# The context's token group first instead of last in layer 0's mixer

### What does this kernel compute?

```python
for l in range(DEPTH):
    update_ctx = l < DEPTH - 1
    ...
    h = rms_norm(x, g_pre_mix[l]) * (1.0 + sc1) + sh1
    hc = rms_norm(ctx, g_pre_mix[l]) * (1.0 + sc1c) + sh1c
    y, yc = token_mixer(h, hc, w_in[l], sink[l], w_conf_dw[l], b_conf_dw[l], conf_ln_g[l],
                        conf_ln_b[l], w_sc_dw[l], g_group[l], w_out[l], cos, sin, update_ctx)
    x = x + gt1 * rms_norm(y, g_post_mix[l])
    h = rms_norm(x, g_pre_ffn[l]) * (1.0 + sc2) + sh2
    x = x + gt2 * rms_norm(conv_ffn(h, w_up[l], w_ffn_dw[l], w_down[l]), g_post_ffn[l])
    if update_ctx:
        ctx = ctx + gt1c * rms_norm(yc, g_post_mix[l])
        hc = rms_norm(ctx, g_pre_ffn[l]) * (1.0 + sc2c) + sh2c
        ctx = ctx + gt2c * rms_norm(conv_ffn(hc, w_up[l], w_ffn_dw[l], w_down[l]), g_post_ffn[l])
```

### What was edited?

TILES gives the order of the mixer's groups: in layer 0 the context's group 4 first and then 0 to 3, in layer 1 as before. Everything that asked for "the last group" asks for TILES[l][-1], now group 3 in layer 0, and the Z buffer of a group goes by its place in the order and no longer by T % 2. The small square buffers (TMPB) of a pair of channels are now both awaited and taken before the first of the two steps. LAG and six entries of RANK have new numbers, which hold for both layers. The core of the diff; the hunks left out make the same replacement in the program of each engine.

```diff
--- before.py
+++ after.py
@@ -112,6 +112,9 @@
     return packs + [(b[1], b[2]) for b in bins]
 
 
+TILES = [[4, 0, 1, 2, 3], [0, 1, 2, 3]]
+
+
 def width(pack):
     return sum(e[2] for e in pack[0])
 
@@ -136,7 +139,7 @@
     return ta, tb, segs, width
 
 
-LAG = {"PE": 0.3232, "ACT": 0.202, "DVE": 0.1919, "POOL": 0.2525, "SP": 0.202}
+LAG = {"PE": 0.3588, "ACT": 0.2242, "DVE": 0.213, "POOL": 0.2803, "SP": 0.2242}
 
 
 def pe(cols):
@@ -152,9 +155,9 @@
 
 
 LATE = ("win", 0, 0, 7)
-RANK = {"ht": 0.0, "rope": 0.0, "conf norm": 0.1, "values": 0.0, "exps": 0.0, "residual": 0.12, "norm": -0.12, "finish": -0.14,
-        "tail ht": -0.18, "transposes": 0.0, "scores": 0.0, "conf": -0.01, "short": 0.28, "tail": -0.08, "late": -0.46,
-        "next": 0.1, "up": 0.48, "gated": 0.53}
+RANK = {"ht": 0.0, "rope": 0.0, "conf norm": 0.1, "values": 0.0, "exps": 0.0, "residual": -0.11, "norm": -0.13,
+        "finish": -0.14, "tail ht": -0.14, "transposes": 0.0, "scores": 0.0, "conf": -0.01, "short": 0.28, "tail": -0.08,
+        "late": -1.0, "next": 0.1, "up": 0.53, "gated": 0.24}
 
 
 def packed(gid):
@@ -517,11 +520,14 @@
                     f_free = take("ps", bank, "ln", l, T, ch0)
                     tb_frees = [take("tmp", 4, "gmm", l, T, 1), None, take("tmp", 5, "gmm", l, T, 3), None]
                 tb_free = tb_frees[ci]
+            elif ci == 0:
+                tbs = [turns("tb", 3), turns("tb", 3)]
+                yield "DVE", [("zc", l, T, ch), hold("tmpb", tbs[0]), hold("tmpb", tbs[1])]
+                tb_frees = [take("tmpb", tbs[i], "gmm", l, T, ch + i) for i in range(2)]
+                tb, tb_free = tbs[0], tb_frees[0]
             else:
-                tb = turns("tb", 3)
-                key = ("tmpb", tb)
-                yield "DVE", [("zc", l, T, ch), hold(*key)]
-                tb_free = take(*key, "gmm", l, T, ch)
+                yield "DVE", [("zc", l, T, ch)]
+                tb, tb_free = tbs[1], tb_frees[1]
             step("gsq", ("DVE", dve(N), ("gsq", l, T, ch)), l=l, T=T, ch=ch, tb=tb, tb_free=tb_free)
             sq.append(tb)
         for ci in range(nch):
@@ -539,11 +545,12 @@
             step("gmul", ("DVE", dve(N) + 0.06, ("zn", l, T, ch)), l=l, T=T, ch=ch, ch0=ch0, tm=tm)
 
     def z_free(l, T):
-        return ("wo", l, T - 2) if T >= 2 else None
+        n = TILES[l].index(T)
+        return ("wo", l, TILES[l][n - 2]) if n >= 2 else None
 
     def conf(l, nT):
         yield "PE", [("roped", l, c, g) for c in range(5) for g in (0, 1)]
-        for T in range(nT):
+        for T in TILES[l]:
             N = tgeom(T)[1]
             for cc in range(2):
                 yield "PE", [hold("ps", 6), hold("tmp", cc), ("uc", l, cc, 4 if T == 4 else min(T + 1, 3)), ("diag", l, cc)]
@@ -560,10 +567,11 @@
     def conf_norm(l, T):
         N = tgeom(T)[1]
         hb = [turns("tb", 3), turns("tb", 3)]
-        hb_free = [None, None]
         for cc in range(2):
-            yield "DVE", [("cvb", l, T, cc), hold("tmpb", hb[cc])]
-            step("hb", ("DVE", 1.1, ("hb", l, T, cc)), l=l, T=T, cc=cc, hb=hb[cc], hb_free=take("tmpb", hb[cc], "var", l, T))
+            yield "DVE", [("cvb", l, T, cc)] + ([] if cc else [hold("tmpb", hb[0]), hold("tmpb", hb[1])])
+            if cc == 0:
+                hb_free = [take("tmpb", hb[i], "var", l, T) for i in range(2)]
+            step("hb", ("DVE", 1.1, ("hb", l, T, cc)), l=l, T=T, cc=cc, hb=hb[cc], hb_free=hb_free[cc])
         yield "PE", [("hb", l, T, 1), hold("ps", 6)]
         step("mean", ("PE", pe(2 * N), ("mean", l, T)), l=l, T=T, hb=hb, f_free=take("ps", 6, "mu", l, T))
         yield "DVE", [("mean", l, T), hold("tmp", 2)]
@@ -708,8 +716,7 @@
         step("wout_ld", ("POOL", 0.6, ("wout", l), 12.8), l=l)
 
     def wup_loads(l):
-        nT = 5 if l < DEPTH - 1 else 4
-        last = [("pv", l, nT - 1, 3, len(att_packs(nT - 1)) - 1)]
+        last = [("pv", l, TILES[l][-1], 3, len(att_packs(TILES[l][-1])) - 1)]
         for half in range(2):
             for p in range(NFF):
                 yield "POOL", [hold("wup", p % 3) if p >= 3 or half else (hold("win", p) if p < 2 else last[0]), ("proj", l, 1), ("ada", l)]
@@ -832,7 +839,7 @@
                 spawn(wup_loads(l))
             else:
                 spawn(wup_after(l))
-            last = nT - 1
+            last = TILES[l][-1]
             spawn(ffn_from(l, nT))
             yield "PE", [("pv", l, last, 3, len(att_packs(last)) - 1), ("za", l, last, 3), ("zc", l, last, 7)]
             spawn(wdn_loads(l))
@@ -1144,7 +1151,7 @@
                 for ch in (3, 5, 7):
                     w.wait_ge(*after("zn", l, T, ch))
                 for k in range(8):
-                    i = mm(psf[2 + hf][:, :], ZT[T % 2][:, k, t * 128:(t + 1) * 128], WOUT[:, k, hf * 512:(hf + 1) * 512], k == 0, k == 7)
+                    i = mm(psf[2 + hf][:, :], ZT[TILES[l].index(T) % 2][:, k, t * 128:(t + 1) * 128], WOUT[:, k, hf * 512:(hf + 1) * 512], k == 0, k == 7)
                 i.then_inc(*mark(*y))
 
             def up(l, half, p, gv, seg, f, f_free, up, **_):
...
```

More of the change, by code:

```diff
@@ L287, in sinks @@
     def sinks(l):
-        yield "SP", [("lden", l - 1, 4, 3)] if l else []
+        yield "SP", [("lden", l - 1, TILES[l - 1][-1], 3)] if l else []
         step("sink", ("SP", 0.1, ("sink", l), 0.5), l=l)
@@ L723, in wdn_loads @@
         for h in range(11):
-            yield "POOL", [("wo", l, nT - 1), ("pv", l, nT - 1, 3, len(att_packs(nT - 1)) - 1), ("gt", l, 0, 2 + 3 * h // 2)]
+            yield "POOL", [("wo", l, TILES[l][-1]), ("pv", l, TILES[l][-1], 3, len(att_packs(TILES[l][-1])) - 1), ("gt", l, 0, 2 + 3 * h // 2)]
             step("wdn", ("POOL", 0.6, ("wdn", l), 3.2), l=l, h=h)
@@ L853, in ffn_from @@
     def ffn_from(l, nT):
-        yield "POOL", [("conv", l, nT - 1, 1), ("za", l, nT - 1, 3)] + [("zc", l, nT - 1, ch) for ch in (4, 5, 6, 7)]
+        yield "POOL", [("conv", l, TILES[l][-1], 1), ("za", l, TILES[l][-1], 3)] + [("zc", l, TILES[l][-1], ch) for ch in (4, 5, 6, 7)]
         step("ffn_from", ("POOL", 0.1, ("ffn_from", l)), l=l, nT=nT)
@@ L862, in gates_after @@
     def gates_after(l, nT):
-        yield "SP", hts_of((l, "tail", nT - 1))
+        yield "SP", hts_of((l, "tail", TILES[l][-1]))
         yield from gates(1, l, [])
@@ L1001, in emit @@
         order, ends = stage_order()
-        last_T = {l: (5 if l < DEPTH - 1 else 4) - 1 for l in range(DEPTH)}
+        last_T = {l: TILES[l][-1] for l in range(DEPTH)}
         block = st.enter_context(nc.Block())
@@ L1448, in zc @@
                 w.wait_ge(*after("aff", l, T, cc))
-                tt(ZT[T % 2][:, 4 + cc, 0:N], TMP[cc][:, 0:N], TMP[2][:, 0:N], ALU.mult).then_inc(*mark("zc", l, T, 4 + cc))
+                tt(ZT[TILES[l].index(T) % 2][:, 4 + cc, 0:N], TMP[cc][:, 0:N], TMP[2][:, 0:N], ALU.mult).then_inc(*mark("zc", l, T, 4 + cc))
             def hd(gid, k, f, o, tiles, which):
@@ L1464, in gsq @@
                 w.wait_ge(*after("za" if ch < 4 else "zc", l, T, ch))
-                z = ZT[T % 2][:, ch, 0:N]
+                z = ZT[TILES[l].index(T) % 2][:, ch, 0:N]
                 tt(SQ[tb][:, 0:N], z, z, ALU.mult).then_inc(*mark("gsq", l, T, ch))
@@ L1493, in shortz @@
                     w.wait_ge(*after("sbs", n))
-                tt(ZT[T % 2][:, 6 + cc, 0:N], SBS[:, cc, q0:q0 + N], TS[cc][:, 0:N], ALU.mult).then_inc(*mark("zc", l, T, 6 + cc))
+                tt(ZT[TILES[l].index(T) % 2][:, 6 + cc, 0:N], SBS[:, cc, q0:q0 + N], TS[cc][:, 0:N], ALU.mult).then_inc(*mark("zc", l, T, 6 + cc))
             def za(l, T, c, z_free):
@@ L1499, in za @@
                 w.wait_ge(*after("rden", l, T, c))
-                tt(ZT[T % 2][:, c, 0:N], psf[4][:, 0:N], ATMP[:, 0:N], ALU.mult).then_inc(*mark("za", l, T, c))
+                tt(ZT[TILES[l].index(T) % 2][:, c, 0:N], psf[4][:, 0:N], ATMP[:, 0:N], ALU.mult).then_inc(*mark("za", l, T, c))
             def pss(u):
@@ L1622, in ffn_from @@
             def ffn_from(l, nT):
-                w.wait_ge(*after("za", l, nT - 1, 3))
+                w.wait_ge(*after("za", l, last_T[l], 3))
                 for ch in (4, 5, 6, 7):
-                    w.wait_ge(*after("zc", l, nT - 1, ch))
-                w.wait_ge(*after("conv", l, nT - 1, 1))
+                    w.wait_ge(*after("zc", l, last_T[l], ch))
+                w.wait_ge(*after("conv", l, last_T[l], 1))
             def wup(l, half, p, w_free):
```

### What did one profiled run look like?

How to read it: one execution, slowest core, us unless ns; L and a number is a source line. 1 busy time by engine, 2 the same in 40 slices (tenths; PEclk the granted TensorE clock), 3 DMA queues, 4 the chain that set the end, 5 groups by cost and what they waited for, 6 DMA issues and landing times.

```text
span 1952.1 us, 34577 instructions; the slowest of 8 cores (1928.8 to 1952.1 us)
## 1 busy us (share of the span) xinstructions
PE 1780.3 (91%) x11290; PEld 916.7 (47%) x11290; DVE 1122.3 (57%) x2228; ACT 976.5 (50%) x1767; POOL 623.8 (32%) x616
## 2 busy tenths in 40 slices
PE   1697999898799999999999899989979999999997
PEld 1353444444355554555644444344434655445543
DVE  2432456556678862599922433656557988148841
ACT  2531366878565542555532422678776655125531
POOL 1122223224444433333333121222135443334423
PEclk9799999999899999999999899999989999999999
DMA  9659636545566632334322533131124864335512
GB/s 187 154 91 145 136 60 147 105 102 143 129 139 111 113 72 96 108 66 67 54 76 96 134 63 55 27 99 61 55 98 94 172 114 76 106 120 89 87 47 84
DMA packets 51822, 194.12 MB, mean 99 GB/s; under 512 B 6592, under 2 KB 6976, under 8 KB 50112
## 3 DMA queue, kind: packets, MB, share of 16 engines
q0 software_dynamic: 27648, 106.05, 33.2%
q1 hardware_dynamic: 24000, 85.87, 12.6%
HBM read 262.25 MB, written 35.68 MB: 153 GB/s over the span
## 4 chain that ended last, share of the span: by engine, by line
PE 73%; DVE 7%; DMA 6%; ACT 6%; issue 5%; POOL 1%; DVEq 0%; POOLq 0%; ACTq 0%; SPq 0%
PE psf L1017 72%; DVE BIG L1346 5%; ACT BIG L1190 4%; DMA BIG<-wada 3%; DMA XT<-x 2%; PE psf L1039 1%; ACT HT L1190 1%; ACT TMP L1190 1%; DMA XT<-xs_scratch 1%; POOL STAT L1555 1%; DVE TMP L1346 0%; DMA BIG<-win 0%; DMA ESC<-sink 0%; ACT XN L1190 0%; DVE BIG L1538 0%
## 5 line engine op out<-in xcount | busy, mean ns | idle before, releaser
L1017 PE MATMUL psf<-HT,BIG 128*128 128x386 bf16 (+5 forms) x4960 | 900.9, 342 | 28.4 <-ACT HT L1190 14.4
L1017 PE MATMUL psf<-BIG 128*128 128x512 bf16 (+8 forms) x3590 | 719.6, 366 | 55.8 <-ACT BIG L1190 28.8
L1017 PEld LDWEIGHTS psf<-HT,BIG 128*128 128x128 bf16 x4960 | 482.9, 98 | 425.1 <-issue 47.5
L1346 DVE SCALAR_TENSOR_TENSOR BIG<-psf,VEC,BIG 128x384 f32<-128x384 f32 (+5 forms) x968 | 580.9, 626 | 64.7 <-ACT BIG L1190 28.6
L1017 PEld LDWEIGHTS psf<-BIG 128*128 128x128 bf16 (+2 forms) x3590 | 303.3, 100 | 450.1 <-issue 158.6
L1190 ACT ACTIVATE BIG<-psf,VEC 128x384 f32<-128x384 f32 (+2 forms) x484 | 284.0, 588 | 270.2 <-PE psf L1017 266.9
L1190 ACT ACTIVATE TMP<-psf 128x512 f32<-128x512 f32 (+1 forms) x156 | 92.3, 592 | 340.4 <-PE psf L1017 336.5
L1644 POOL TENSOR_TENSOR BIG<-BIG 128x1152 bf16<-128x1152 bf16 (+1 forms) x88 | 197.1, 2240 | 165.2 <-DVE BIG L1346 165.2
L1555 POOL TENSOR_TENSOR STAT<-STAT,NHALF 128x1 f32<-128x1 f32 x138 | 88.8, 644 | 490.6 <-DVE STAT L1343 490.2
L1190 ACT ACTIVATE BIG<-psf 128x512 bf16<-128x512 f32 (+2 forms) x362 | 197.3, 587 | 76.2 <-PE psf L1017 74.5
L1620 POOL TENSOR_TENSOR XT<-XT,TMP 128x512 f32<-128x512 f32 x136 | 174.3, 1302 | 64.9 <-DVE TMP L1346 64.7
(11 more groups left out here) (79 smaller groups left out, 997.8 us busy)
## 6 DMA issues: line engine op xcount, KB each, us to landing
BIG<-wup POOLq DMA_DIRECT2D x88, 512.0 KB, 5.3
xs_scratch<-XT SPq DMA_DIRECT2D x52, 512.0 KB, 2.6
XT<-xs_scratch SPq DMA_DIRECT2D x51, 512.0 KB, 3.8
BIG<-wada POOLq DMA_DIRECT2D x40, 512.0 KB, 7.3
XT<-x SPq DMA_DIRECT2D x32, 512.0 KB, 6.5
BIG<-win POOLq DMA_DIRECT2D x32, 512.0 KB, 6.0
BIG<-wdn POOLq DMA_DIRECT2D x22, 512.0 KB, 5.4
out<-XT SPq DMA_DIRECT2D x16, 512.0 KB, 2.7
```

Of the source, the lines that this page charges most:

```text
L1017: return pe.matmul(out, lhsT, rhs, start=start, stop=stop, skip_group_check=True)
L1346: return dve.scalar_tensor_tensor(out=out, in0=in0, scalar=s, in1=in1, op0=op0, op1=op1)
```

### What were the times without the change?

| what | us |
|---|---|
| median of three runs | 2012.12 |
| lowest and highest of them | 1952.69, 2042.73 |
| the profiled execution, its own time | 1953.61 |
| its span on the slowest core (core 4) | 1952.1 |
| spans of the eight cores | 1928.8 to 1952.1 |
| granted TensorE clock, mean of each core | 0.971 to 0.984 |

### What did the forecast say?

TensorE was taken as the bound, its matmuls filling 1780.3 of 1952.1 us. 3.6 us won at the handover plus perhaps 3, less about 2 at the mixer's start, net about 5, gave 1948 us; range 1930 to 2015 us.

### Did it help?

Change in run time: -0.25%.

| | kernel before | changed kernel |
|---|---|---|
| median of 21 runs, us | 1955.06 | 1948.36 |
| lowest, us | 1948.23 | 1944.39 |
| granted TensorE clock, mean of each core | 0.971 to 0.984 | 0.973 to 0.985 |
| spans of the cores, profiled execution, us | 1928.8 to 1952.1 | 1933.0 to 1945.8 |

The ratio to the kernel before is 0.9975, 95% interval 0.9965 to 0.9986: 0.25% or 4.9 us faster (0.0025 x 1955). Medians are drawn up by executions in which one die is slowed, for both kernels alike; the ratio leaves those out.

What follows compares the result with a forecast made beforehand.

Steps and rivals of the forecast that it cites:

- The step on the handover: Handover from layer 0's mixer to its FFN: 17.1 us of TensorE idle time would become 13.5 us, 3.6 us won.
- The step that only idle time can change: Whole kernel: arithmetic stays the same, so only the 172 us in which TensorE stands idle can change.
- The step on the pairs: Weight wait at layer 0's handover and the paired buffers: perhaps 3 us more won together.
- The step on the mixer's start: Start of layer 0's mixer: about 2 us lost, as the 256-column context group delays groups 0 to 3.
- The danger named: Whole kernel: new ranks could make each of 88 FFN pairs wait a quarter microsecond more, adding 22 us: 1970 us.

### Why was the prediction right in its sum and wrong in its terms?

**The forecast time held, in part by luck.** It said 1948 us, about 5 us faster than the kernel before; measured were 1948.36 us and a ratio of 0.9975 (0.9965 to 0.9986), 4.9 us faster. That the handover from layer 0's mixer to its FFN was the place to look was right. But the terms that made up the 5 us did not come as told, as the next paragraphs say, so that their sum fits is luck.

**Main cause of the small outcome.** A stall that has nothing to do with the mixer ate part of the gain. ScalarE stands at an exp of layer 1's sink values, whose 4 KB load has not landed, for 6.05 us before and for 8.11 us after, and all that TensorE does at this place hangs behind ScalarE. With the sink values loaded early, so that ScalarE never waits for them, the kernel before took 0.9969 of its time and the changed kernel 0.9932: removing the stall is worth 6.1 and 8.4 us, nearly one for one, and layer 0's first down projection starts 5.9 and 8.9 us earlier. Between those two kernels without the stall, the order with its pairs and ranks is worth 0.9932 / 0.9969 = 0.9963, 7.2 us of 1955 (by the intervals of the two ratios, an estimate of 3 to 11 us). So about 7 us were bought and about 2 given back. That 7.2 - (8.4 - 6.1) gives the measured 4.9 us proves nothing, as all of it is reckoned from the same ratios; what carries the 2 us is the stall in the traces, 2.06 us longer on the mean of eight cores; the times alone do not resolve it.

**The step on the handover failed in size.** The prediction took the 17.1 us for which TensorE of the slowest core is idle in the handover, compared them with the 13.5 us at the end of layer 1's mixer, and counted 3.6 us as won. On the mean core the idle time from 480 to 560 us stayed where it was, 15.2 us before and 15.3 after. It read TensorE's three gaps by their named releasers (a weight load, VectorE, ScalarE) and followed none of them further. The gap of 3.66 us that names VectorE leads on: VectorE had waited 5.36 us for ScalarE, and ScalarE 6.54 us for the sink load, all in the trace of the kernel before. With that stall gone from the changed kernel, the idle time from 500 to 560 us fell from 8.3 to 2.1 us.

**The step that only idle time can change did not hold as told.** The prediction said that with the same arithmetic only the 172 us in which TensorE is idle could change. In the profiled executions the mean core's idle time was 171.8 us before and 173.1 after, while its busy time fell from 1770.8 to 1765.5 us with as many matmuls. Over the eight kernels that were run the busy time lay between 1764.2 and 1777.5 us, nearly as wide a range as that of the idle time, 165.5 to 183.3, and the kernel with the most idle time was also the one with the longest busy time. How much of the 5.3 us is the change and how much the one execution is open.

**The step on the pairs was a guess, and they matter in two ways.** "Perhaps 3 us" were given to the weight wait and the paired buffers together. With the pairs alone the kernel took 0.9979 (0.9965 to 0.9993). The traces point to why: the weight loads are then issued just behind the sink load, which lands in 1.6 to 4.9 us, and ScalarE's stall falls from 6.05 to 0.8 us. With the pairs and the early load the ratio was 0.9991 (0.9971 to 1.0010), no gain on top, and no better than the early load without the pairs (0.9969, 0.9953 to 0.9985). The pairs are needed, too, for the new order to be woven at all.

**The step on the mixer's start is not shown.** It charged 2 us to the context's coming first. From 200 to 450 us the mean core idles 21.8 us after and 20.6 before. But with the old order and the new ranks it idles 21.7 us, and with the new order and the old ranks 20.3, so the 1.2 us go with the ranks rather than with the context's place.

**The danger named was real, but in another place than told.** The prediction feared that new ranks could make every pair of FFN tiles wait longer. They don't: from 560 to 720 us the mean core is idle 1.5 us in both kernels. But ranks and order belong together. With the new ranks and the old order the kernel took 1.0057, with the old ranks and the new order 1.0100, with both 0.9975, and with neither (the pairs alone) 0.9979. In the kernel with old ranks and new order TensorE is idle for 19.5 of the 60 us from 500 us on: 8.0 us in one gap behind ScalarE and VectorE, and three times 3.0 us where the last group's output projections run one behind the other and no FFN matmul fills the time.

**What stays open.** From its first input projection to its first down projection layer 1 took 569.1 us on the mean core before and 567.1 after. The three kernels with the new ranks took 563.9 to 567.1 us there, the five with the old ones 567.2 to 572.6, so the ranks probably gain about 3 us in layer 1; but two kernels that weave layer 1 alike differed by 5.4 us in one execution each, and no run has the new ranks in layer 1 alone. Nor was it measured which of the six ranks, or the lags, makes the new order pay, nor why the sink load lands later in the changed kernel (9.6 to 12.6 us after its issue, 7.4 to 10.2 before). The early load also takes a wait out of the SP queue, and what that is worth was not measured by itself. The ratios come from separate series of executions, each against the kernel before in its own series.

### What carries over to other kernels?

When a named releaser is itself an engine with an in-order queue, look at what that engine waited for, and go on until a row names none: an exp of 0.21 us that nobody needs for 700 us held up ScalarE for 8 us, and TensorE with it. Loads that depend on nothing but the input belong at the start, in a buffer of their own; here 32 bytes a partition bought 8.4 us in the changed kernel, where the reordering of a whole stage, with the stall in it, had bought 4.9. A new order and the priorities it was woven with should be judged together, and after a reordering that moves the time little, the first question is which old stall has grown.

### What did the runs show of the hardware?

A 4 KB load on the SP queue took 1.6 to 4.9 us from issue to landing (2.8 on the mean core) where three loads of 512 KB were issued on GpSimd's queue 0.3 to 0.4 us behind it, in the kernel in which only the buffers were taken in pairs. It took 7.4 to 10.2 us (8.5) where the same three loads were issued up to 2 us ahead of it, in the kernel before, and 9.6 to 12.6 us (11.3) where a 512 KB load of its own queue also stood 0.4 us ahead, in the changed kernel. The size of a transfer tells little of when it lands; its place among the others does. The Trainium skill, page "DMA: Bandwidth & Descriptors", section "Queues, rings and completion order", says that each DMA engine takes turns between its queues, a packet at a time. In the kernel before the 4 KB had their queue to themselves, with nothing issued on it for 27 us and more, and such turns did not keep them from three times the time that they took ahead of the weight loads.

The Trainium skill, page "DMA: Bandwidth & Descriptors", section "Rules for kernel authors", advises to issue a DMA early and to wait on its semaphore late. Done so for this one load, the changed kernel's ratio went from 0.9975 to 0.9932: this trace agrees.

A gap costs more than its length: after the 7.22 us in which TensorE did next to nothing, eight FFN matmuls took 2.62 us that took 1.53 without the gap. The stretch from 500 to 520 us has a granted clock of 0.62, that is, it is in part at 1.2 of 2.4 GHz. The other kernels point the same way between 480 and 560 us: with 8.5 us idle the mean core's granted clock is 0.93 there, with 15.2 us 0.92, and with 26.7 us 0.82. It is not the idle time alone, though: the changed kernel, with 15.3 us idle, has 0.88.
